# A hybrid decoder step on eight cores: the depthwise conv in 128x32 tiles of TensorE, and another input stage

## The edit

The conv is done wholly by TensorE. Channels are taken 32 at a time: a 128x32 weight holds four taps for 32 channels, and four such tiles, one for each quarter of the channels, write the four partition quarters of a PSUM bank, eight times for 32 taps (the last is zero). Their moving data is MT, four copies of each quarter of UT, each shifted by one more row; 16 DMAs for each chunk make it (sp_shift). The taps on VectorE, acc and the large diagonals go. In the input stage the transposes use four banks, x has four buffers, chunks 0 and 1 are both made within it, the second weight tile is asked for after seven blocks, and x from block 4 on is asked for once the first weight tile has landed. Two q, k, v projections are issued ahead of the last conv.

```diff
-        xs = [alloc("xs%d" % i, [128, D], F32, at=offs["AT"] + i * D * 4) for i in range(3)]
-        xnb_a = xnb + [alloc("xnb2a", [128, D], BF16, at=offs["AT"] + 3 * D * 4)]
+        xs = [alloc("xs%d" % i, [128, D], F32, at=offs["AT"] + i * D * 4) for i in range(4)]
+        xnb_a = xnb + [alloc("xnb2a", [128, D], BF16, at=offs["AT"] + 4 * D * 4)]
...
-        UT = [alloc("UT%d" % i, [128, 1664], BF16) for i in range(2)]
+        UT = [alloc("UT%d" % i, [128, 1056 + HW], BF16) for i in range(2)]
+        MT = [alloc("MT%d" % i, [128, 4, 1664], BF16, at=offs["AT"] + i * 13312) for i in range(2)]
         sig = [alloc("sig%d" % i, [128, 416], F32) for i in range(2)]
-        diag = [alloc("diag%d" % i, [128, 31, 128], BF16) for i in range(2)]
-        acc = [alloc("acc%d" % i, [128, 1152], F32) for i in range(2)]
+        diag = [alloc("diag%d" % i, [128, 32, 32], BF16) for i in range(2)]
...
-        START = [("n", b) for b in range(6)] + [("d", 0), ("g", 0, 0)] + [("n", b) for b in (6, 7, 8)] + \
-            [("g", 0, 1), ("n", 9), ("t", 8), ("t", 9), ("g", 0, 2)]
+
+        GSEQ = [(c, tg) for tg in range(3) for c in range(2)] + [(c, tg) for c in range(2, 8) for tg in range(3)]
+        GI = {ct: i for i, ct in enumerate(GSEQ)}
+        START_PE = [("t", b) for b in range(4)] + [("g", 0), ("g", 1), ("t", 4), ("t", 5), ("t", 6), ("g", 2),
+                                                   ("t", 7), ("t", 8), ("g", 3), ("t", 9), ("g", 4), ("g", 5)]
+        START_ACT = [("s", 0), ("s", 1), ("s", 2), ("v", 0), ("s", 3), ("v", 1), ("v", 2), ("v", 3),
+                     ("s", 4), ("s", 5), ("v", 4), ("s", 6), ("v", 5), ("v", 6), ("g", 0), ("g", 1),
+                     ("s", 7), ("s", 8), ("v", 7), ("s", 9), ("v", 8), ("g", 2), ("v", 9), ("g", 3), ("g", 4), ("g", 5)]
+        START_DVE = [("n", 0), ("n", 1), ("v", 0), ("n", 2), ("v", 1), ("n", 3), ("v", 2), ("v", 3), ("d", 0),
+                     ("n", 4), ("n", 5), ("v", 4), ("n", 6), ("v", 5), ("v", 6), ("g", 0), ("g", 1),
+                     ("n", 7), ("n", 8), ("v", 7), ("n", 9), ("v", 8), ("g", 2), ("v", 9), ("g", 3), ("g", 4), ("g", 5)]
...
+        def trbank(n, g):
+            return 4 + g if n < 10 else 6 + g % 2
+
         def pe_norm_tr(e, n, xb):
 
             e.wait_ge(s_xn, n + 1)
             for g in range(4):
-                bank = 6 + g % 2
-                done = 2 * n + g // 2
+                bank = trbank(n, g)
+                done = 2 * n + g // 2 if n >= 10 else 2 * (n - 1) + g // 2 + 1
...
-            need = (t1_ + 127) // 128 if c == 0 else 10
+            need = (t1_ + 127) // 128
...
         def pe_conv(e, c, g):
+
             i = 3 * c + g
-            bank, ut, dg = PB[4 + i % 4], UT[c % 2], diag[c % 2]
+            bank, mt, dg = PB[4 + i % 4], MT[c % 2], diag[c % 2]
             e.wait_ge(s_diag, c + 1)
-            e.wait_ge(s_u, 3 * c + 3)
-            e.wait_ge(d_hist[c % 2], 16 * (c // 2 + 1))
+            e.wait_ge(d_m[c % 2], 256 * (c // 2 + 1))
             if i >= 4:
                 e.wait_ge(s_y, i - 3)
             else:
                 e.wait_ge(s_evd, 20)
                 e.wait_ge(s_eva, 20)
-            for j in range(NT_DVE, 31):
-                if g < 2:
-                    o = 2 + g * 512 + j
-                    ins = e.matmul(bank[:, 0:512], dg[:, j, :], ut[:, o:o + 512], start=(j == NT_DVE), stop=(j == 30))
-                else:
-                    o = 1056 + j * 16
-                    ins = e.matmul(bank[:, 0:128], dg[:, j, :], ut[:, o:o + 128], start=(j == NT_DVE), stop=(j == 30))
+            for m in range(8):
+                for q in range(4):
+                    if g < 2:
+                        o = g * 512 + 4 * m
+                        out, rhs = bank[32 * q:32 * q + 32, 0:512], mt[:, q, o:o + 512]
+                    else:
+                        out = bank[32 * q:32 * q + 32, 0:128].rearrange("p (s t) -> p s t", t=8)
+                        rhs = mt[:, q, 1054:1662].rearrange("p (s j) -> p s j", j=38)[:, :, 4 * m:4 * m + 8]
+                    ins = e.matmul(out, dg[:, 4 * m + q, :], rhs, start=(m == 0), stop=(m == 7),
+                                   tile_position=(0, 32 * q))
             ins.then_inc(s_cm, 1)
...
+            for what, i in START_PE:
+                if what == "t":
+                    pe_norm_tr(e, i, xnb_a[i % 3])
+                else:
+                    pe_glu(e, *GSEQ[i])
             for c in range(8):
                 for g in range(3):
-                    if c + 1 < 8:
+                    if 2 <= c + 1 < 8:
                         pe_glu(e, c + 1, g)
+                if c == 7:
+                    pe_qkv_proj(e, 0)
+                    pe_qkv_proj(e, 1)
+                for g in range(3):
                     pe_conv(e, c, g)
             pe_states(e)
             li = 0
             for qi in range(nq):
-                pe_qkv_proj(e, qi)
+                if qi >= 2:
+                    pe_qkv_proj(e, qi)
...
+        def dve_pat(e):
+            e.wait_ge(s_ident, 1)
+            e.tensor_reduce(out=pat[:], in_=identf[:].rearrange("p (a i) -> p i a", i=32), op=ALU.add,
+                            axis=mybir.AxisListType.X).then_inc(s_pat, 1)
+
         def dve_diag(e, c):
             if c == 0:
                 e.wait_ge(d_convp, 16)
-                e.wait_ge(s_ident, 1)
+                e.wait_ge(d_convw, 16)
+                e.wait_ge(s_pat, 1)
             if c >= 2:
                 e.wait_ge(s_cm, 3 * (c - 1))
-            e.tensor_tensor(out=diag[c % 2][:, NT_DVE:31, :], in0=ident[:].unsqueeze(1).to_broadcast([128, NE, 128]),
-                            in1=convp[:, c, NT_DVE:31].unsqueeze(2).to_broadcast([128, NE, 128]),
+            e.tensor_tensor(out=diag[c % 2][:], in0=pat[:].unsqueeze(1).to_broadcast([128, 32, 32]),
+                            in1=convw[:, c, :].unsqueeze(2).to_broadcast([128, 32, 32]),
                             op=ALU.mult).then_inc(s_diag, 1)
-
-        def dve_taps(e, c, g):
-            ut, ac = UT[c % 2], acc[c % 2]
-            for j in range(tapcut[g], tapcut[g + 1]):
-                wj = convp[:, c, j:j + 1]
-                base = 2 * (c * NT_DVE + j)
-                if j == 0:
-                    e.wait_ge(s_u, 3 * c + 3)
-                    e.wait_ge(d_hist[c % 2], 16 * (c // 2 + 1))
-                    e.tensor_scalar(ac[:, 0:1024], ut[:, 2:1026], wj, None, op0=ALU.mult).then_inc(s_tap, 1)
-                    e.tensor_scalar(ac[:, 1024:1152], ut[:, 1056:1184], wj, None, op0=ALU.mult).then_inc(s_tap, 1)
-                else:
-                    e.wait_ge(s_tap, base - 1)
-                    e.scalar_tensor_tensor(out=ac[:, 0:1024], in0=ut[:, 2 + j:1026 + j], scalar=wj, in1=ac[:, 0:1024],
-                                           op0=ALU.mult, op1=ALU.add).then_inc(s_tap, 1)
-                    o = 1056 + j * 16
-                    e.wait_ge(s_tap, base)
-                    e.scalar_tensor_tensor(out=ac[:, 1024:1152], in0=ut[:, o:o + 128], scalar=wj,
-                                           in1=ac[:, 1024:1152], op0=ALU.mult, op1=ALU.add).then_inc(s_tap, 1)
 
         def dve_y(e, c, g):
             i = 3 * c + g
-            bank, ac, bias = PB[4 + i % 4], acc[c % 2], convp[:, c, 31:32]
+            bank, n = PB[4 + i % 4], 512 if g < 2 else 128
             e.wait_ge(s_cm, i + 1)
-            e.wait_ge(s_tap, 2 * (c + 1) * NT_DVE)
-            if g < 2:
-                ins = e.scalar_tensor_tensor(out=yT[:, c, g * 512:(g + 1) * 512], in0=bank[:, 0:512], scalar=bias,
-                                             in1=ac[:, g * 512:(g + 1) * 512], op0=ALU.add, op1=ALU.add)
-            else:
-                ins = e.scalar_tensor_tensor(out=yT[:, c, 1024:1152].rearrange("p (s t) -> p s t", t=8),
-                                             in0=bank[:, 0:128].rearrange("p (t s) -> p s t", s=16), scalar=bias,
-                                             in1=ac[:, 1024:1152].rearrange("p (t s) -> p s t", s=16),
-                                             op0=ALU.add, op1=ALU.add)
-            ins.then_inc(s_y, 1)
+            e.tensor_scalar(yT[:, c, g * 512:g * 512 + n], bank[:, 0:n], convp[:, c, 0:1], None,
+                            op0=ALU.add).then_inc(s_y, 1)
...
+            pool_hist(e, 0)
+            pool_hist(e, 1)
+            e.wait_ge(s_sq, 7)
             pool_load_w(e, 1)
-            pool_hist(e, 0)
-            for c in range(7):
+            for c in range(1, 7):
...
+        def sp_shift(e, c):
+            e.wait_ge(s_u, GI[c, 2] + 1)
+            if c >= 2:
+                e.wait_ge(s_cm, 3 * (c - 1))
+            for q in range(4):
+                for a_ in range(4):
+                    e.dma_start(out=MT[c % 2][32 * a_:32 * a_ + 32, q, :],
+                                in_=UT[c % 2][32 * q:32 * q + 32, 2 + a_:1666 + a_]).then_inc(d_m[c % 2], 16)
+
         def sp_program(e):
```

(112 more changed lines are left out.)

## The computation

```python
z = rms_norm(h, g) @ w_in                      # 2048 -> 3584 columns
q, k, v, a, b = split(z)                       # a, b: 1024 channels each
u = a * sigmoid(b)
# causal depthwise convolution: 31 taps, each channel by itself
y[t, ch] = sum(u[t - 30 + j, ch] * w_dw[j, ch] for j in range(31)) + b_dw[ch]
conv = silu(layer_norm(y))
attn = sliding_window_attention(rope(q), rope(k), v, sinks)
h = h + concat(attn, conv) @ w_out
h = h + relu(rms_norm(h) @ w_up)**2 @ w_down
```

## Baseline

| what | value |
|---|---|
| median of 3 runs | 1772.88 us (1772.44 to 1838.47) |
| the profiled execution's own time | 1772.83 us |
| its span, slowest core | 1771.3 us (cores 1767.2 to 1771.3) |
| TensorE busy (matmuls) | 1585.6 us, 90% |
| VectorE busy | 608.8 us, 34% |
| ScalarE busy | 371.1 us, 21% |
| conv matmuls of 512 columns (L330), busy | 70.3 us, 305 recorded |
| VectorE taps of 1024 columns (L789), busy | 102.2 us, 80 of 1277 ns |
| first conv matmul | 110.7 us |
| states after the conv (L341) begin | 311.4 us |

### One profiled run, no edit

One profiled execution on the slowest core, in us unless ns is written; L12 is line 12 of the kernel. 1 busy time (PEld: TensorE's weight loads), 2 busy tenths in 40 slices (PEclk: granted clock), 3 DMA queues, 4 the chain that ended last, 5 costly groups with the idle time before them and its releaser, 6 DMA issues.

```text
span 1771.3 us, 22486 instructions; the slowest of 8 cores (1767.2 to 1771.3 us)
## 1 busy us (share of the span) xinstructions
PE 1585.6 (90%) x8420; PEld 813.3 (46%) x8516; DVE 608.8 (34%) x1024; ACT 371.1 (21%) x722; POOL 65.8 (4%) x66
## 2 busy tenths in 40 slices
PE   1489997888766996589999999999999999999997
PEld 1245553444222443256644466544566544565443
DVE  2449889344444223322212122222222222222226
ACT  3410000455566222121100011100011000111222
POOL 1000000000100000000000000000000000000000
PEclk9889998999799998789999999999999999999999
DMA  9704433743950543046444464544636354463635
GB/s 225 147 1 54 54 51 51 137 84 48 204 34 1 128 63 48 1 72 79 64 70 74 53 86 52 82 62 62 82 49 95 48 77 66 58 86 48 91 53 214
DMA packets 121544, 135.29 MB, mean 76 GB/s; under 512 B 18528, under 2 KB 116704, under 8 KB 117376
## 3 DMA queue, kind: packets, MB, share of 16 engines
q0 software_dynamic: 114864, 94.47, 41.2%
q1 hardware_dynamic: 6576, 39.38, 7.2%
HBM read 217.69 MB, written 15.99 MB: 132 GB/s over the span
## 4 chain that ended last, share of the span: by engine, by line
PE 78%; DVE 7%; issue 7%; ACT 6%; DMA 3%; DVEq 0%; ACTq 0%; POOL 0%; another core or an unknown queue 0%; POOLq 0%
PE pb L468 28%; PE pb L485 28%; PE pb L449 7%; PE pb L306 4%; PE pb L312 4%; PE pb L330 3%; DMA W<-w_in 3%; DVE den L901 1%; ACT den L655 1%; ACT den L653 1%; DVE AT L906 1%; PE pb L291 1%; DVE t L830 1%; DVE t L827 1%; DVE rt L845 1%
## 5 line engine op out<-in xcount | busy, mean ns | idle before, releaser
L468 PE MATMUL pb<-xT,W 128*128 128x384 bf16 x3072 | 501.0, 326 | 0.0
L485 PE MATMUL pb<-W,AT 128*128 128x512 bf16 x2256 | 494.8, 379 | 2.5
L468 PEld LDWEIGHTS pb<-xT,W 128*128 128x128 bf16 x3072 | 300.9, 98 | 199.7 <-issue 1.2
L485 PEld LDWEIGHTS pb<-W,AT 128*128 128x128 bf16 x2304 | 225.4, 98 | 271.4
L707 ACT ACTIVATE rtmp<-pb 128x384 f32<-128x384 f32 x192 | 94.3, 491 | 779.0 <-PE pb L468 779.0
L982 DVE TENSOR_TENSOR AT<-rtmp 128x384 bf16<-128x384 f32 x192 | 107.3, 559 | 395.8 <-ACT rtmp L707 395.8
L991 DVE TENSOR_TENSOR h<-h,pb 128x512 f32<-128x512 f32 x144 | 99.1, 688 | 377.1 <-PE pb L485 377.1
L449 PE MATMUL pb<-W,AT 128*128 128x512 bf16 x563 | 137.0, 406 | 1.1 <-issue 0.7
L375 PE MATMUL pb<-W,xT 128*128 128x512 bf16 x436 | 101.1, 383 | 7.5 <-DVE rt L845 7.1
L789 DVE SCALAR_TENSOR_TENSOR acc<-UT,convp,acc 128x1024 f32<-128x1024 bf16 x80 | 102.2, 1277 | 0.0
L449 PEld LDWEIGHTS pb<-W,AT 128*128 128x128 bf16 x576 | 59.6, 104 | 76.6 <-issue 17.5
(11 more groups left out here) (121 smaller groups left out, 852.2 us busy)
## 6 DMA issues: line engine op xcount, KB each, us to landing
W<-w_up POOLq DMA_DIRECT2D x16, 2048.0 KB, 20.9
W<-w_down POOLq DMA_DIRECT2D x16, 2048.0 KB, 17.3
xs<-xin SPq DMA_DIRECT2D x10, 1024.0 KB, 11.5
h<-xin SPq DMA_DIRECT2D x9, 1024.0 KB, 12.9
W<-w_in POOLq DMA_DIRECT2D x8, 1024.0 KB, 28.0
W<-w_out POOLq DMA_DIRECT2D x4, 2048.0 KB, 17.5
y<-h SPq DMA_DIRECT2D x8, 1024.0 KB, 4.2
W<-w_in POOLq DMA_DIRECT2D x3, 2048.0 KB, 17.4
```

The lines of the kernel that those rows point to most:

```text
L468: ins = e.matmul(bank[:, 0:384], W[tile % 2][:, kc, fc * 128:(fc + 1) * 128], xT[:, kc, 128 + tg * 384:128 + (tg + 1) * 384], start=(kc == ...
L485: ins = e.matmul(PB[6 + k][:], AT[:, c, (b - 1) * 128:b * 128], W[tile % 2][:, c, :], start=(c == 0), stop=(c == 15))
```

## On the chip

The kernel now needs 2.9% less time.

| what | value |
|---|---|
| median of 4 runs | 1721.24 us |
| ratio to the kernel before | 0.9712, 95% interval 0.9693 to 0.9731 |
| the profiled execution's own time | 1721.22 us |
| its span, slowest core | 1719.7 us (cores 1714.8 to 1719.7) |

What follows compares the result with a forecast made beforehand. TensorE sets the pace from the first conv to the states, VectorE only after the last gate and value matmuls; -35 - 13 - 34 + 8 = -74 us, 4 us kept back, gives 1703 us, 1676 to 1735 in 8 of 10 cases.

Steps and rivals of the forecast that it cites:

- conv matmuls of eight chunks: TensorE's conv: sets of four tiled matmuls take 5.3 us a chunk, 42 us for eight instead of 77, a gain of 35.
- the end that VectorE's taps held: Behind the last gate and value matmuls, where VectorE was the limit: without its taps 13 us more gained.
- input stage with chunk 1 in it: Before the first conv: chunk 1's 16 us move to TensorE's idle time, conv reached at 92 us; 16 + 18 us won.
- waits for the shifted copies: Shift DMAs before the conv: first conv waits about 6 us, the last 2; later ones hide behind matmuls.
- kept back: Reserve on the whole sum: 4 us for the clock and for DMAs that collide.
- The rival: Conv: a set's four tiles run serially, 15.4 us a chunk, about 1800 us; slower by over 2% given 0.05.
- milder price: Conv: serial tiles with the input stage's gain kept would end near 1775 us; no chance of its own given.

## Afterwards

### Why the prediction was right in its main step and too hopeful in two others

The kernel went from 1773.0 to 1721.2 us because a chunk's conv fell from 9.66 us for 20 taps on TensorE, with 11 more on VectorE, to 4.07 us for all 31. The numbers that show the cause: with 28 of every 32 matmuls sent to one 128x32 tile, instead of spread over four, a chunk took 14.35 us and the kernel 1795.3 us; with the old input stage put back and only the tiled conv and the two projections ahead of its last chunk kept, it took 1727.0 us. So 46 of the 52 us come with the conv, its taps gone from VectorE included.

The terms of the forecast, from the traces (us; negative is a gain):

| term | forecast | measured | from |
|---|---|---|---|
| conv matmuls of eight chunks | -35 | -39 | 8 x (9.66 - 4.07) = 44.7, less 2.9 and 2.8 for the first and last at a low clock |
| the end that VectorE's taps held | -13 | -15 | beyond the last conv's own matmuls 15.7 us (25.4 - 9.66) became 0.8 |
| input stage with chunk 1 in it | -34 | -20 | chunks 0 and 1 done at 101.8, before 110.7 + 10.8 = 121.5 |
| waits for the shifted copies | +8 | +22 | 13.65 and 8.38 |
| kept back | +4 | 0 | |
| sum | -70 | -52 | |

**The tiles.** The forecast was that sets of four matmuls on different columns cost little more than one; right. It gave 5.3 us a chunk because four weight loads would show beside each set. They did not: the five chunks that the chain shows whole took 4.05 to 4.07 us, which is 8 x 213 ns twice and 8 x 56 ns (3.9 us) and nearly nothing more. The rival, that the four tiles run one after another, is what the kernel with one tile showed, but not this change. Its milder price was added up wrong: serial tiles with the input stage's gain kept come, by the forecast's own terms, to 1703 + 8 x (15.4 - 5.3) = 1784 us, and not 1775. The forecast did not say that the order in the queue matters: with eight matmuls in a row for each tile a chunk took 8.47 us and the kernel 1750.6. The Trainium skill, "TensorEngine Tiling (Array Packing)", section "Tiling Modes", says that different tiles can load weights and run matmuls in parallel; the trace agrees, 4.07 us against 14.35. The same page of the Trainium skill gives up to 4x where one dimension is at most 32, under "Theoretical Speedup"; 15.4 us worked out for a serial chunk against 4.07 is 3.8x.

**VectorE's end.** That TensorE and not VectorE paces the stretch, except behind the last chunk, was right, and its size, 13 us against 15, near.

**The input stage: mis-sized.** The forecast said that it moved 16 us of chunk 1 and ended 18 us earlier, 34 together. Two things were wrong. One of chunk 1's three groups was already done at the first conv of before, so only 10.8 us could move:

```profile
105.30 2.76 PE L306 MATMUL pb<-xT,W 128*128 128x384 bf16 x16
107.90 2.76 PE L312 MATMUL pb<-xT,W 128*128 128x384 bf16 x16
110.72 4.27 PE L330 MATMUL pb<-UT,diag 128*128 128x512 bf16 x19
```

And the stage ended at 101.8 us, not 92. The forecast didn't see that the small load of esink now stood behind x, the gains and the tables, 23 us to landing, and that ScalarE's first instruction waits for it, until 28.6 us instead of about 12. The first weight tile landed at 40.0 us, near the 38 forecast, but the first gate group began at 48.4, because the blocks of x were not transposed yet. From there the stage took 53.4 us, near the 54 that lie between 38 and 92 in the forecast: the miss is the start. With esink asked for first the group began at 43.7 us, the stage again took 53.6, and the mean span of the cores was 4.4 us shorter. There it waited for the weights, which landed over 3 us later; why is not shown.

**The shifts: the step that failed most.** The forecast priced 16 DMAs at 0.33 us of issue each, 5.2 us, and 9 with the transfer. They took about 0.64 us each with what lies between, 10.6 us in all, and landed 7.2 us after the last issue: 17.7 us from 97.4 to 115.1. The forecast took the price of one large load for that of a copy of 32 partitions. Nothing covers this for the first conv but one group of 5.6 us, so TensorE stood for 13.7 us, its granted clock fell to 1.2 GHz, and it paid 2.9 us more in the conv. That is where most of the input stage's gain went: with the old stage, 16 us of chunk 1's matmuls stand in that wait. Put back to the old stage, the kernel lost 4 to 6 us (1727.0 against 1721.2); with two groups of other work moved into the wait it took 1713.3 us.

The forecast came out 18 us too low. The input stage and the waits were each 14 us worse than forecast; the conv and its end were 6 us better and 4 had been kept back, so part of the error was covered by luck, and the range held the rest.

What stays open: what the first wait is beside issue. Issuing from two queues cut the last conv's wait by 3.8 us and the first one's by only 1.7. A weight tile was loading beside both, so that alone does not explain the difference; delaying the tile was not tried.

### What to carry to other kernels

Before you count the gain of finishing a stage earlier, follow the first consumer behind it: here an input stage 20 us earlier was worth 4 to 6, because a DMA chain of 18 us started only at its end. Give such a chain independent work to hide behind, even the same work in another order. Check what the first instruction of each engine waits for whenever loads are reordered: a load of 8 KB held ScalarE for 28.6 us. And where small matmuls are packed in tiles, let neighbours in the queue use different tiles: that order took 4.07 us a chunk here, eight in a row for each tile 8.47.

### What the runs showed of the hardware

- The order in the queue decides how many tiles run: round robin over four tiles 4.07 us a chunk, eight in a row on each tile 8.47, one tile 14.35. By the matmuls that fall in a microsecond, 24 to 28, 12 to 14, and 6 or 7, that is four tiles at work, two, and one. Why it is two in the middle case is not shown.
- Four weight loads of about 97 ns each, for four tiles that share all 128 rows, hide within 213 ns. The Trainium skill, "TensorE: Matmul & The Clock Gate", section "Part 3: Packing small matmuls — row/col tiling", says that a weight load overlaps with matmuls only on other rows of the array; the traces differ (20 loads in a microsecond in which TensorE is busy throughout, and 4.07 us a chunk against 3.9 for the matmuls alone), and the measurement decides.
- A DMA of 32 partitions of 3.3 KB each costs its queue 0.6 us to issue, a 1 MB load of x 0.33 us. On two queues at once each took 0.69 to 0.88 us (5.53 us and 7.02 us for 8).
- In a gap of 13.7 us without matmuls the granted clock went to 0.50 (1.2 GHz), and the first conv behind it took 7.01 us in place of 4.07. Behind a wait of 2.5 us it took 4.13.
